# A hybrid decoder layer on eight cores: x copied by token class in the opening, half of each head's values ahead of its scores

## What was changed

x is now read twice. The first reading goes to three staging buffers; ScalarE copies each 128x1024 tile from there into `x_cls`, ordered by token class, and then squares it in place; GpSimd, not VectorE, adds the squares. L985 and the transposes of x take their tiles from `x_cls`. The second reading fills `x_raw` for the split of h, later, after the transposes. The first queries' weights come ahead of the second key tile, the x tiles are spread over more of the stream, and the memory's norm is made in the turn buffers, with `mk` 0 and 1 taken from PSUM later.

In each differential head the order is: first key half, second key half, query, half of the values, scores, halo scores, the other values, halo maxima. The turns of the probabilities (`difference`) move from the first key half into the second, the halo sums stay in the first. VectorE and ScalarE follow that order.

```diff
-    order = [("kt", 2, 0), ("kt", 2, 1)] + [("q", 2, h) for h in range(DIL_H)] + ...
+    order = [("kt", 2, 0), ("q", 2, 0), ("q", 2, 1), ("kt", 2, 1), ("q", 2, 2), ("q", 2, 3)] + ...
...
-X_AFTER = {9: 0, 10: 1, 11: 2, 12: 3, 13: 4, 14: 5, 16: 6, 17: 7}
+X_FIRST = (0, 1)
+X_AFTER = {12: 2, 16: 3, 17: 4, 20: 5, 22: 6, 23: 7}
+ADD_AFTER = {2: 1, 3: 2, 4: 3, 6: 4, 7: 5, 8: 6, 9: 7}
+X_AGAIN = RAW + TILE["wv", 2, 0] - 1
...
             def load_x(k):
+                if k >= 3:
+                    sp.wait_ge(x_acc, max(1, k - 3))
+                sp.dma_start(x_stage[k % 3], x[k]).then_inc(x_in[k], 16)
+
+            def load_x_again(k):
+                if k == 0:
+                    sp.wait_ge(tb_full, TURN[token_key(2 * NB - 1)] + 1)
                 sp.dma_start(x_raw[:, k, :], x[k]).then_inc(x_in[k], 16)
...
+            def add_square(k):            # GpSimd
+                squares = x_squares(k)
+                pool.wait_ge(x_sq, k + 1)
+                if k > 1:
+                    pool.wait_ge(x_acc, k - 1)
+                pool.tensor_tensor(acc_x, squares, acc_x if k > 1 else x_squares(0), ALU.add).then_inc(x_acc, 1)
...
             for i in range(len(SPLIT_TILES)):
                 split(i)
...
+                if i in ADD_AFTER:
+                    add_square(ADD_AFTER[i])
                 if i == 9:
                     root(x_rt, pj_free, FILL["x_sums",] + 1, x_root)
...
-            for k in range(NK):
-                pe.wait_ge(x_in[k], 16)
+            pe.wait_ge(x_classed, NK)
...
-                    last = pe.matmul(tile_bank(c)[:, 0:n], x_raw[:, k, c::NB], qp_all[:, k, r, first:first + n],
+                    last = pe.matmul(tile_bank(c)[:, 0:n], x_cls[:, k, c, :], qp_all[:, k, r, first:first + n],
...
             def square_x(k):              # ScalarE
                 act.wait_ge(x_in[k], 16)
...
-                act.activation(sq_x[k % 2], x_raw[:, k, :], ACT.Square).then_inc(x_sq, 1)
+                act.activation(x_cls[:, k, :, :], x_stage[k % 3].rearrange("p (m c) -> p c m", c=NB), ACT.Copy).then_inc(x_classed, 1)
+                act.wait_ge(x_classed, k + 1)
+                act.activation(x_stage[k % 3], x_stage[k % 3], ACT.Square).then_inc(x_sq, 1)
...
             for h in range(DIFF_H):       # TensorE
-                steps = diff_steps(h - 1) if h else ...
+                steps, turns = diff_steps(h - 1) if h else (...)
+                while h and len(steps) < 3:
+                    steps.insert(len(steps) - 1, lambda: None)
                 project(("k", h, 0), ("k", h), HALF, tokens_of(h_hi, 0), tokens_of(h_lo, 0), steps)
+                project(("k", h, 1), ("k", h), HALF, tokens_of(h_hi, HALF), tokens_of(h_lo, HALF), turns)
                 project_own(("q", h), TILE["q", h])
-                project(("k", h, 1), ("k", h), HALF, tokens_of(h_hi, HALF), tokens_of(h_lo, HALF), steps)
...
+                pair_values(0)
...
                 halo_scores()
-                pair_values(0)
-                halo_maxima()
-                pair_values(1)
+                pair_values(1)
+                halo_maxima()
```

More of the change, by code:

```diff
@@ L79, in stream @@
 def stream():
-    order = [("kt", 2, 0), ("kt", 2, 1)] + [("q", 2, h) for h in range(DIL_H)] + [("mk", 0), ("mk", 1), ("kt", 2, 2), ("kt", 2, 3), ("mk", 2),
+    order = [("kt", 2, 0), ("q", 2, 0), ("q", 2, 1), ("kt", 2, 1), ("q", 2, 2), ("q", 2, 3)] + [("mk", 0), ("mk", 1), ("kt", 2, 2), ("kt", 2, 3), ("mk", 2),
              ("q", 1, 0), ("q", 1, 1), ("mk", 3), ("q", 1, 2), ("q", 1, 3), ("mk", 4), ("kt", 1, 0), ("kt", 1, 1), ("mk", 5),
@@ L163 @@
 GATES_EARLY = 4
-EARLY = [("q", 2, 0), ("q", 2, 1), ("qp", 2, 0), ("q", 2, 2), ("q", 2, 3), ("mk", 0), ("mk", 1), ("qp", 2, 1), ("mk", 2),
+EARLY = [("q", 2, 0), ("q", 2, 1), ("q", 2, 2), ("qp", 2, 0), ("q", 2, 3), ("mk", 0), ("mk", 1), ("qp", 2, 1), ("mk", 2),
          ("q", 1, 0), ("q", 1, 1), ("mk", 3), ("q", 1, 2), ("q", 1, 3), ("mk", 4), ("qp", 1, 0), ("mk", 5), ("qp", 1, 1),
@@ L171 @@
 LATE_VALUES = [("mv", 2), ("mv", 3)]
-X_UNDER = {("mk", 2): 0, ("q", 1, 0): 1, ("q", 1, 1): 2, ("mk", 3): 3, ("q", 1, 2): 4, ("q", 1, 3): 5, ("mk", 4): 6, ("mk", 6): 7}
-X_AFTER = {9: 0, 10: 1, 11: 2, 12: 3, 13: 4, 14: 5, 16: 6, 17: 7}
-TABLES_AFTER = range(13, 19)
+X_UNDER = {("mk", 0): 0, ("mk", 2): 1, ("q", 1, 0): 2, ("q", 1, 3): 3, ("mk", 4): 4, ("qp", 1, 0): 5, ("mk", 5): 6, ("mk", 6): 7}
+X_FIRST = (0, 1)
+X_AFTER = {12: 2, 16: 3, 17: 4, 20: 5, 22: 6, 23: 7}
+ADD_AFTER = {2: 1, 3: 2, 4: 3, 6: 4, 7: 5, 8: 6, 9: 7}
+X_AGAIN = RAW + TILE["wv", 2, 0] - 1
+TABLES_AFTER = range(18, 24)
 X_SPREAD = ("mv", 0)
-ROUND_UNDER = {("mk", 0): (1,), ("q", 1, 0): (3,), ("q", 1, 2): (4,), ("mk", 6): (8, 9), ("x_sums",): (10, 11), ("mv", 1): (12, 13)}
-ROUND_AFTER = {("mk", 1): (2,), ("mk", 4): (5,), ("mk", 5): (6, 7), ("mv", 1): (14, 15)}
+ROUND_UNDER = {("mk", 0): (1,), ("q", 1, 0): (3,), ("q", 1, 2): (4,), ("mk", 6): (9,), ("x_sums",): (10, 11), ("mv", 1): (12, 13)}
+ROUND_AFTER = {("mk", 1): (2,), ("mk", 4): (5, 6), ("qp", 1, 0): (7,), ("mk", 5): (8,), ("mv", 1): (14, 15)}
 ACT_ROUNDS = 24
@@ L217, in plan @@
                 turn(key)
+        if item == ("mk", 1):
+            turn(("mem_sums",))
+            turn(("mem_rows",))
         if item == X_SPREAD:
@@ L257, in plan @@
         project(("k", h, 0))
+        project(("k", h, 1), TILE["k", h])
         project(("q", h), TILE["q", h])
-        project(("k", h, 1), TILE["k", h])
         if h:
             diff_turns(turn, h - 1)
+        project(("v", h, 0))
         project(("h", h))
-        project(("v", h, 0))
         project(("v", h, 1))
@@ L385, in trunk_layer @@
         _, qp_all, x_raw = phase(("gap0", [P, h_at - PAD]), ("qp_all", [P, NK, 4, QP_R]), ("x_raw", [P, NK, S]))
+        _, _, x_cls = phase(("gap9", [P, h_at - PAD]), ("gap10", [P, NK * 4 * QP_R]), ("x_cls", [P, NK, NB, P]))
         _, by_token = phase(("gap8", [P, h_at]), ("by_token", [P, BLOCKS, D]))
@@ L398, in trunk_layer @@
         mem_v = view(11 * S, 2 * D).rearrange("p (j e) -> p j e", j=2)
-        sq_x, acc_x = [view(8 * S + i * S, S) for i in range(2)], view(10 * S, S)
+        x_stage, acc_x = [rstd_x[:, :]] + [view(8 * S + i * S, S) for i in range(2)], view(10 * S, S)
         own_sqs = view(13 * S, NK * Q).rearrange("p (k q) -> p k q", k=NK)
@@ L412, in trunk_layer @@
         p_edge = view(14912 + 4 * P, 2 * P)[0:4 * DIL_H, :]
-        mem_sqs = view(8 * S, NK * MEM).rearrange("p (k m) -> p k m", k=NK)
+        mem_sqs = view(6 * S, NK * MEM).rearrange("p (k m) -> p k m", k=NK)
         u_mid = view(2 * S, NK * 4 * MIDS).rearrange("p (k r h x) -> p k r h x", k=NK, r=4, h=DIL_H)
@@ L488, in trunk_layer @@
         x_sq, x_acc, x_root = (sem("x_" + n) for n in ("sq", "acc", "root"))
-        x_hi, x_lo = sem("x_hi"), sem("x_lo")
+        x_hi, x_lo, x_classed = sem("x_hi"), sem("x_lo"), sem("x_classed")
         first_own_in = [sem(f"first_own_in{i}") for i in range(2)]
@@ L558, in loaded @@
             slot = (n - W_TAIL) % TAIL_RAW
-            return tail_in[slot], 16 * ((n - W_TAIL) // TAIL_RAW + 1 + (slot < NK))
+            return tail_in[slot], 16 * ((n - W_TAIL) // TAIL_RAW + 1 + 2 * (slot < NK))
         def by_act(i):
@@ L590, in over, with x_squares @@
             return ap.unsqueeze(1).to_broadcast([P, n, ap.shape[-1]])
+        def x_squares(k):
+            return x_stage[k % 3]
         def tile_bank(c):
@@ L687, in _ @@
                 load(n)
+            for k in X_FIRST:
+                load_x(k)
             sp.dma_start(lam_rows.rearrange("p i e -> p (i e)"), lambdas).then_inc(lam_in, 16)
@@ L694, in _ @@
                     load_x(X_AFTER[n])
+                if n == X_AGAIN:
+                    for k in range(NK):
+                        load_x_again(k)
                 if n in TABLES_AFTER:
@@ L758, in _ @@
                 if i == 1:
+                    pool.wait_ge(tb_free, TURN["mem_sums",] + 1)
+                    pool.tensor_scalar(mem_rt, mem_rt, 1.0 / D, EPS, ALU.mult, ALU.add).then_inc(mem_ms, 1)
                     root(mem_rt, mem_ms, 1, mem_root)
+                if i in ADD_AFTER:
+                    add_square(ADD_AFTER[i])
                 if i == 9:
@@ L818, in project_own @@
                         pe.wait_ge(own_gained, k // 4 + 1)
+                    if key == ("q", 2, 0) and k == 6:
+                        own_first_sums()
+                    if key == ("q", 2, 1) and k == 4:
+                        own_rows_spread()
                     last = pe.matmul(pj(key, Q), raw_tile(n)[:, k, :], h_own[:, k, :], start=(k == 0), stop=(k == NK - 1))
@@ L850, in mem_sums @@
             def mem_sums():
+                key = ("mem_sums",)
                 pe.wait_ge(mem_added, 3)
-                pe.wait_ge(qp_free_act, 3)
-                token_sums(SC + 1, [mem_sqs[:, 0, :]], (0, P), P).then_inc(mem_ss, 1)
+                wait_turn(key)
+                token_sums(tb(key), [mem_sqs[:, 0, :]], (0, P), P).then_inc(tb_full, 1)
```

(77 more changed lines are left out.)

17 lines of the change are left out of this document (1 added, 16 removed).

## What the kernel has to compute

```python
h = rmsnorm(x, mix_norm_g)
dq, dk, dv, sq, sk, sv, gcols = split(h @ w_in)
o_diff = diff_attention(...)   # 8 heads, two 64-wide softmax maps each, ALiBi, causal,
                               # a = p[0] - lam * p[1]; values 128 wide
o_dil = dilated_mixer(...)     # 3 groups x 4 heads x 128, (window, dilation) =
                               # (128,1), (512,4), (2048,16); 129 strided keys per query
y = g_diff * (o_diff @ w_branch_diff) + g_dil * (o_dil @ w_branch_dil)
x = x + y @ w_out
hq, mn = rmsnorm(x, cross_norm_g), rmsnorm(mem, mem_norm_g)
mk, mv = split(mn @ w_ckv)
x = x + cross_attention(hq @ w_cq, mk, mv) @ w_co      # 4 heads
a, b = split(rmsnorm(x, ffn_norm_g) @ w_up)
x = x + (gelu(causal_dwconv(a)) * b) @ w_down
return rmsnorm(x, final_norm_g)
```

## Baseline

| what | value |
|---|---|
| timed runs (3) | 755.82, 756.58, 779.38 us; median 756.58 |
| the profiled execution | 757.61 us, span 755.8 us |
| TensorE busy | 94% of the span |
| VectorE, ScalarE, GpSimd busy | 44%, 30%, 24% |
| TensorE busy in 0 to 19, 19 to 38, 57 to 76 us | 8.01, 15.17, 13.29 us of 19 |
| DMA share in 0 to 19, 19 to 38, 38 to 57, 57 to 76, 76 to 95 us | 0.87, 0.75, 0.98, 0.84, 0.70 |
| DMA share in 133 to 152 and 152 to 190 us | 0.00, 0.07 |
| TensorE busy in 266 to 494 us | 216.5 of 228 us (six windows of 38) |
| weight load of L985 (x at stride 8) and of L1050 (contiguous) | 336 and 190 ns, at 402 and 328 ns for the median or mean matmul |
| ScalarE, one pass over 128x1024 of x | 1050 ns |
| cores: span and granted clock | cores 2 to 5: 734 to 738 us, 0.98; cores 0, 1, 6, 7: 752 to 756 us, 0.94 to 0.95 |

### Its profile

How to read it: one execution, slowest core, us unless ns; L and a number is a source line. 1 busy time by engine, 2 the same in 40 slices (tenths; PEclk the granted TensorE clock), 3 DMA queues, 4 the chain that set the end, 5 groups by cost and what they waited for, 6 DMA issues and landing times.

```text
span 755.8 us, 12117 instructions; the slowest of 8 cores (734.3 to 755.8 us)
## 1 busy us (share of the span) xinstructions
PE 707.3 (94%) x5053; PEld 659.3 (87%) x5053; DVE 330.3 (44%) x657; ACT 223.2 (30%) x484; POOL 184.1 (24%) x112
## 2 busy tenths in 40 slices
PE   4796999999999989999999998999999999999996
PEld 3796999889999869798887977979999979999995
DVE  1654340223622244454565457444122232567775
ACT  2454630244545222212121221212110223434342
POOL 2522670000046510051025006000100000644442
PEclk9998999999988878888999999999999999999999
DMA  8798652010495130102103010301699998899960
GB/s 247 219 296 278 227 174 73 1 56 1 159 279 144 53 111 1 56 6 108 56 1 112 1 57 13 100 29 59 201 295 325 312 339 301 260 294 315 323 238 28
DMA packets 35880, 116.21 MB, mean 154 GB/s; under 512 B 4961, under 2 KB 8674, under 8 KB 35314
## 3 DMA queue, kind: packets, MB, share of 16 engines
q1 hardware_dynamic: 32962, 111.89, 47.1%
q10 hardware_dynamic: 2864, 3.55, 1.4%
HBM read 112.80 MB, written 2.62 MB: 153 GB/s over the span
## 4 chain that ended last, share of the span: by engine, by line
PE 82%; DMA 5%; DVE 5%; issue 3%; SPq 2%; ACT 2%; POOL 2%; DVEq 0%; POOLq 0%; ACTq 0%
PE ps L1269 14%; PE ps L819 8%; PE ps L799 6%; PE ps L901 6%; PE ps L801 6%; PE ps L800 6%; PE ps L903 5%; PE ps L902 5%; PE ps L985 4%; PE ps L833 4%; DMA raw<-w_stream 3%; PE ps L1050 3%; PE ps L1066 2%; DMA tail_raw<-w_stream 2%; PE ps L1158 2%
## 5 line engine op out<-in xcount | busy, mean ns | idle before, releaser
L730 POOL TENSOR_TENSOR w_lo<-raw,w_hi 128x1024 fp32r<-128x1024 f32 x40 | 97.7, 2455 | 156.9 <-ACT w_hi L1956 155.5
L1269 PEld LDWEIGHTS ps<-xg,tail_raw 128*128 128x128 f32 x832 | 96.4, 190 | 1.6
L1269 PE MATMUL ps<-xg,tail_raw 128*128 128x130 f32 x832 | 97.2, 275 | 0.0
L819 PE MATMUL ps<-h_own,raw 128*128 128x130 f32 x576 | 73.3, 287 | 4.7 <-DMA raw<-w_stream 4.7
L901 PE MATMUL ps<-w_hi,h_hi 128*128 128x256 f32 x256 | 76.8, 300 | 0.0
L819 PEld LDWEIGHTS ps<-h_own,raw 128*128 128x128 f32 x576 | 71.6, 202 | 6.0 <-DMA raw<-w_stream 5.3
L799 PE MATMUL ps<-h_hi,w_hi 128*128 128x512 f32 (+1 forms) x192 | 76.5, 399 | 0.0
L902 PE MATMUL ps<-w_lo,h_hi 128*128 128x256 f32 x256 | 75.1, 293 | 0.0
L903 PE MATMUL ps<-w_hi,h_lo 128*128 128x256 f32 x256 | 75.0, 293 | 0.0
L801 PE MATMUL ps<-h_hi,w_lo 128*128 128x512 f32 (+1 forms) x192 | 71.5, 373 | 0.0
L800 PE MATMUL ps<-h_lo,w_hi 128*128 128x512 f32 (+1 forms) x192 | 71.5, 372 | 0.0
(11 more groups left out here) (290 smaller groups left out, 1316.1 us busy)
## 6 DMA issues: line engine op xcount, KB each, us to landing
tail_raw<-w_stream SPq DMA_DIRECT2D x102, 512.0 KB, 8.2
raw<-w_stream SPq DMA_DIRECT2D x92, 512.0 KB, 5.7
x_raw<-x SPq DMA_DIRECT2D x8, 512.0 KB, 13.5
attn<-mem SPq DMA_DIRECT2D x2, 512.0 KB, 13.3
mem_keys<-attn ACTq DMA_DIRECT2D x1, 1024.0 KB, 8.4
mem_values<-attn ACTq DMA_DIRECT2D x1, 1024.0 KB, 4.1
mk<-mem_keys SPq DMA_DIRECT2D x1, 1024.0 KB, 21.8
mv<-mem_values SPq DMA_DIRECT2D x1, 1024.0 KB, 13.1
```

The source lines that it names most:

```text
L730: pool.tensor_tensor(lo, raw_tile(n), hi.bitcast(F32), ALU.subtract).then_inc(w_ready, 1)
L819: last = pe.matmul(pj(key, Q), raw_tile(n)[:, k, :], h_own[:, k, :], start=(k == 0), stop=(k == NK - 1))
L1269: last = pe.matmul(ps[:, pair_bank(key), j * Q:(j + 1) * Q], raw_tile(n)[:, k, :], source[:, k, :], start=(k == 0), stop=(k == NK - 1))
```

## Measured

Change in run time: -1.2%.

The changed kernel takes 750.24 us (median of 4; 746.24 to 765.19) where the kernel before, run beside it, takes 760.86 us. The ratio is 0.988, with a 95% interval of 0.984 to 0.993: 1.2% less, about 9 us, and not the 17 us forecast.

What follows compares the result with a forecast made beforehand. TensorE was taken to set the end nearly everywhere. From 756.6 us, 9 for class scores, 8 for heads and 2 for the opening gave 737.6, or 739 with a little clock loss; range 721 to 752.

Steps and rivals of the forecast that it cites:

- The class scores: Class-score matmuls: all 128 fall from 248 to 173 ns each, 9.6 us, of which 9 us is kept.
- The heads: Eight heads: work placed before k_lo is needed removes TensorE's wait, up to 11 us, less 3 given back; net 8.
- a late halo: Heads: halo maxima come last, right before the next head, so their sum may arrive late; 3 us given back.
- The opening: Before the class scores: relief from spreading x and delay from GpSimd's adds nearly cancel; net 2 us won.
- relief by spreading x: Opening: spreading x relieves some of TensorE's waits of 7.2 and 4.7 us for weights, 4.2 for a low part.
- delay by GpSimd's additions: Opening: seven GpSimd adds of about 2.6 us, 18 us in all; the sum of x waits for the last.
- The three waits that the forecast named: Opening: TensorE waits 7.2 and 4.7 us for weights and 4.2 us for a low part.
- strongest way to the other side: Adds and copies hold GpSimd and ScalarE, sum of x 15 us late; halo stalls each head 1 us more; 763 us.
- The second reading of x: Second load of x falls into a stretch with idle DMA queues and costs nothing.
- The clock: Whole kernel: a little lost to the clock, lower on four cores in the profile; 737.6 becomes 739 us.

## Looking back

### Why the prediction was right in two terms and wrong in the third

The prediction was 739 us with a range of 721 to 752. The measured 750 lies inside it, near its upper end, but the gain is about half of the 17 us forecast, so the sum was wrong. All stages below are compared on cores whose mean granted clock is 0.97 or more.

**The class scores: right.** Forecast was 9 us from loading x in class order instead of at stride 8. A load fell from 336 to 190 ns and the stage from 35 to 36 us to 27 to 28 us, 8 us. The same loads in plain order on the kernel before, which leave out the right choice of tokens and everything else of the new opening, gave the same 27.0 us. The Trainium skill, page "SBUF — State Buffer", section "Door 1: The DMA port swizzle", says that SBUF has 16-byte cachelines and that accesses which each cross to a new one pay a penalty; an element at every 32 bytes does, and the two load times here agree in direction.

**The heads: right in what goes away, partly lucky in size.** Forecast was 8 us net from putting the query and half the values between the second key half and the scores, 3 us of it given back by a late halo. The stretch with the heads fell from 354 to 346 us. With this part alone the kernel took 766.5 us against 773.37. The wait for the low part of the second key half (11.5 us at full clock, 9.6 on the slowest core) is gone, and the halo sums wait 2.1 us. Two amounts that the forecast did not have nearly cancel: 3.4 us more stand ahead of the product of the values, waiting for nothing that the profile shows, and TensorE is busy 2.1 us less.

**The opening: wrong, and the main cause of the outcome.** The forecast said that relief by spreading x and delay by GpSimd's additions would nearly cancel, net 2 us won. Instead the class scores begin at 117.2 us where they began at 105.0: 12 us lost out of 16 won. That this is the missing gain was shown with the new heads and the faster loads but the old opening: 717.2 us on cores at clock 0.97 or more, against 733.7 before and 731.4 for the changed kernel.

In the opening TensorE's waits grew from 20.7 to 30.3 us in the mean of these cores, and its busy time for the same instructions from 84.2 to 86.8 us, at granted clocks of 0.94 and 0.92. Nearly all of the growth in waits is one row: TensorE waits 6.2 to 13.0 us, 9.8 in the mean, for ScalarE's copies out of the absorb, the product of the queries with the key weights, where there was no such wait before.

The relief did not come. The three waits that the forecast named, on weights twice and on a low part, were 15.8 us together and are 15.4: the longest stayed (7.4 to 8.8 us, it was 7.4 to 8.1), the second fell by 2.7 us in the mean (but that product now waits 2.1 us for VectorE on most cores), and the third rose by 2.0.

The delay was priced at the wrong place. The forecast priced GpSimd's time (18 us of additions; they took 2.4 us each, 16.7 in all) and looked for it at the sum of the squares of x, where TensorE waits only 0.3 to 1.9 us for the last addition. Its own strongest way to the other side, with the copies on ScalarE in it, had nearly the size, 15 us, but also put the loss at that sum. It did not see three others:

- *A buffer wait that stands in the queue of all weights.* Three staging buffers make the DMA queue wait for GpSimd's additions, 5 us before the fourth tile of x and 12 to 17 us before the last, and every weight tile behind x waits with it.
- *An order.* ScalarE rounds the weights of the memory's seventh key tile (mk 6) ahead of the copies that free the banks of the third of the four absorbs. The tile is not there yet, ScalarE stands 1.5 to 8.3 us, and TensorE 4.4 to 11.1 us, over the eight cores. The Trainium skill, page "TensorE: Matmul & The Clock Gate", section "Architectural detail: the array is 16× 32×32, not 1× 128×128", calls ScalarE's queue strictly first in, first out; the trace agrees, since on core 3 the copies, whose data had been there since about 70 us, ran at 79.7 us right behind the rounding.
- *ScalarE's own load.* A class copy at stride takes 2.1 us and not the 1.05 us of a plain pass, and the eight copies make ScalarE 64 us busy before the class scores instead of 46.7.

The first two are a knot: the last tile of x waits for the fourth addition, which waits for the low part of mk 6's weights, which waits for that rounding. With the rounding moved alone, the wait went on some cores from the third absorb to the fourth (6.8 us on one), the DMA queue stood 13 to 18 us, and the class scores still began at 113 to 118 us. With the rounding moved and five buffers, the kernel took 725.6 us on cores at clock 0.97 or more, and the class scores began at 112.2 us. So the knot is 5 of the 12 us. The other 7 were not taken apart by a run. By the traces some 5 of them are waits (26.0 us in the mean, against 20.7 before) and 2 busy time (86.3 us): on one of its cores that kernel waits 3.6 us for ScalarE's absorb copies, 2.8 for its copies of transposed weights, 2.4 for the last addition and 6.0 for low parts, for which the kernel before waited 4.0. With the additions back on VectorE and five buffers it was no better (726.1 us); and halving the price of the copies alone did not move the start clearly (109.7 to 118.4 us), because the wait for the late tile stayed.

**The second reading of x: right.** Its 4 MB fell where the DMA engines were idle, and the stage between the class scores and the late products takes 49.5 us in the median (49.4 to 52.3), where it took 51.0.

**The clock: a remainder, and luck.** The full-clock spans differ by 2.3 us in the runs on one chip and by 4.9 us between the two profiled executions, the slowest cores by about 9. In the profile before, core 7 had its low clock in the heads (0.91 in 192 to 564 us) and took 372 us for a stretch of 354. In the profile after, core 5 had it in the opening and the stages behind (0.80 to 122 us, 0.75 in the class scores), and lost about 5 us in each of these two and 3 in the next. So the low clock cost 18 us in the one execution and 13 in the other, and part of the 9 us, and of the 750 lying in the forecast range, is where it fell. Whether the waits of the new opening made it cheaper there was not tested.

### What to carry to other kernels

When a transfer has to wait for a free buffer, look at what stands behind it in the same queue: a stop of 12 to 17 us before one tile of x held every weight tile behind it. How much of such a stop counts is another question: with more buffers the next weight tile left only 6.5 us earlier, because it then waited for its own buffer. When work is put ahead of or between the copies that free another engine's banks, ask for each piece whether its own input has landed by then; an engine that is busy for 64 of 117 us can still stop TensorE for 10 us by its order. And price the preparation of a cheaper access before the access itself: here 8 us of faster loads were bought with 12 us of opening, and a one-line variant that only changes the addresses shows the upper bound of such a gain in one run.

### What the runs showed that was not expected

- A copy of 128x1024 that reads at stride 8 costs ScalarE 2.1 us, a plain one 1.05 us.
- TensorE executes the same 645 matmul instructions before the class scores in 85.4 us of busy time before (core 5, clock 0.94, idle 20.6 us of 106) and in 88.0 us after (core 2, clock 0.91, idle 24.4 us of 112.3). Longer waits and a lower clock do not go together core by core: core 6 after idles 35.7 us and is busy 86.0 us at clock 0.92.
- Across the full-clock cores of one execution the start of the class scores spread over 2.6 us before and over 9.4 us after. In the other executions profiled at full clock it was 5.2 us with the old opening, 6.4 with the new one and 3.8 with the new one after both repairs, so that these few executions do not fix by how much the new opening is less even.
